# A fifth piece in the streamed weights' buffer of a hybrid attention, RWKV-7 and PEER layer

**Profile.** How to read it: one execution, slowest core, us unless ns; L and a number is a source line. 1 busy time by engine, 2 the same in 40 slices (tenths; PEclk the granted TensorE clock), 3 DMA queues, 4 the chain that set the end, 5 groups by cost and what they waited for, 6 DMA issues and landing times. The chain is left out here.

```text
span 3858.6 us, 51050 instructions
## 1 busy us (share of the span) xinstructions
PE 2985.7 (77%) x17733; PEld 1921.7 (50%) x17733; DVE 2780.8 (72%) x5655; ACT 1439.9 (37%) x3929; POOL 1262.9 (33%) x1135
## 2 busy tenths in 40 slices
PE   6857668978888897859688897767687977866676
PEld 5846456655535564537346574544244644432221
DVE  2324887567889788668888796778687784786676
ACT  3212443234365354324453453233442352333232
POOL 0011222122334432323344433334335432434443
PEclk8878778988889998979789998888888789889888
DMA  5377756899989999999999999999899799999998
GB/s 160 125 276 289 280 214 253 317 380 359 408 343 385 386 413 417 409 360 414 361 366 399 416 417 394 418 374 392 334 342 410 312 374 399 410 419 421 413 421 332
DMA packets 262995, 1380.68 MB, mean 358 GB/s; under 512 B 33913, under 2 KB 70521, under 8 KB 126402
## 3 DMA queue, kind: packets, MB, share of 16 engines
q0 software_dynamic: 152064, 1107.36, 70.9%
q1 hardware_dynamic: 110674, 270.07, 18.8%
HBM read 1345.64 MB, written 32.70 MB: 357 GB/s over the span
## 5 line engine op out<-in xcount | busy, mean ns | idle before, releaser
L2077 POOL DMA_INDIRECT ring<-in_uv_dram,expert_id x1056 | 1222.3, 1157 | 2547.6 <-PE acc L2316 1306.0
L2203 DVE CUSTOM_DVE_ANT_0 ring<-ring,h_tile 128x1024 f32<-128x1024 f32 x1056 | 1277.7, 1226 | 368.4 <-DMA ring<-in_uv_dram,expert_id 333.2
L2316 PE MATMUL acc<-ring,diag 128*128 128x512 f32 (+1 forms) x2472 | 1312.0, 673 | 290.3 <-ACT diag L2281 217.4
L2316 PEld LDWEIGHTS acc<-ring,diag 128*128 128x128 f32 (+1 forms) x2472 | 490.0, 209 | 899.4 <-issue 498.2
L2102 DVE SCALAR_TENSOR_TENSOR y_dve<-ring,weights,y_dve 128x1024 f32<-128x1024 f32 x429 | 550.1, 1282 | 42.3 <-ACT weights L2269 25.3
L2263 ACT ACTIVATE acts<-dots 128x2 f32<-128x2 f32 x528 | 107.2, 203 | 983.1 <-DVE dots L2203 981.1
L816 PE MATMUL front<-hT,weights_in 128*128 128x257 f32 (+6 forms) x1600 | 309.5, 351 | 33.2 <-DVE hT L1582 25.6
L1163 PE MATMUL front<-h2T,weights_in 128*128 128x256 f32 (+2 forms) x1280 | 265.0, 365 | 64.6 <-DMA weights_in<-in_w_all_dram 63.2
L816 PEld LDWEIGHTS front<-hT,weights_in 128*128 128x128 f32 (+2 forms) x1600 | 266.8, 192 | 88.7 <-DVE hT L1582 28.8
L1163 PEld LDWEIGHTS front<-h2T,weights_in 128*128 128x128 f32 x1280 | 230.9, 209 | 116.2 <-issue 93.5
L2281 ACT ACTIVATE diag<-ident,weights 128x128 f32<-128x128 f32 x593 | 221.7, 391 | 108.7 <-PE acc L2316 81.9
(11 more groups left out here) (332 smaller groups left out, 3491.1 us busy)
## 6 DMA issues: line engine op xcount, KB each, us to landing
weights_in<-in_w_all_dram SPq DMA_DIRECT2D x340, 512.0 KB, 9.1
ring<-in_uv_dram,expert_id POOLq DMA_INDIRECT x1056, 13.0
s_unit<-score_rows SPq DMA_DIRECT2D x66, 128.0 KB, 10.4
score_rows<-score_out SPq DMA_DIRECT2D x64, 128.0 KB, 8.6
sub_keys<-in_sub_keys_dram SPq DMA_DIRECT2D x5, 1024.0 KB, 18.9
h_tile<-in_final_g_dram SPq DMA_DIRECT2D x9, 512.0 KB, 7.9
x_rows<-in_x_dram SPq DMA_DIRECT2D x8, 512.0 KB, 11.4
x_rows<-x_rows SPq DMA_DIRECT2D x8, 512.0 KB, 7.8
```

Source lines behind the costliest of these rows:

```text
L2077: e.indirect_dma_start(out=self.ring[:, kk % RING, :], out_offset=None, in_=self.i["uv"], in_offset=bass.IndirectOffsetOnAxis(ap=self.idx[ ...
L2203: n = e.tensor_tensor_reduce(part, part, self.hrow[:, m % 2, :], 1.0, 0.0, ALU.mult, ALU.add, self.dot[:, z, k:k + 1])
L2316: z = e.matmul(self.acc[0:n, d, :], self.diag[:, (at - 1) % 4, 0:n], self.ring[:, kk % RING, D + d * 512:D + (d + 1) * 512], start=first, ...
```

**Starting point.**

| what | before |
|---|---|
| time, median of 3 runs | 3851.28 us (3844.05 to 3851.41) |
| profiled execution: its own time, its span | 3860.35 us, 3858.6 us |
| TensorE matmul busy | 2985.7 us, 77% |
| VectorE busy | 2780.8 us, 72% |
| ScalarE busy | 1439.9 us, 37% |
| GpSimd busy | 1262.9 us, 33% |
| moved by DMA | 1380.68 MB, mean 358 GB/s |
| of that the indirect loads of expert rows | 1107.36 MB |
| chain that ended last: expert rows' DMA, streamed weights' DMA | 15%, 4% of the span |

**Task.**

```python
proj = h @ lp["w_in"] + lp["b_in"]
w_log = -jax.nn.softplus(-(lp["w0"] + jnp.tanh(wl) @ lp["w2"]).astype(f32)) - 0.5
a = jax.nn.sigmoid((lp["a0"] + al @ lp["a2"]).astype(f32))
g = jax.nn.sigmoid(gl) @ lp["g2"]
...
merged = gate_a * (att @ lp["w_up_a"]) + gate_b * (rw @ lp["w_up_b"])
x = x + merged @ lp["w_o"]
h2 = rms_norm(x, lp["norm2_g"]).reshape(b * t, D_MODEL)
...
q = (xt @ w_query).reshape(PEER_BLOCK, PEER_HEADS, 2, D_KEY_HALF)
s = jnp.einsum("thcd,hcnd->thcn", q, sub_keys).astype(jnp.float32)
sv, si = lax.top_k(s, PEER_TOPK)
cand_s = (sv[:, :, 0, :, None] + sv[:, :, 1, None, :]).reshape(PEER_BLOCK, PEER_HEADS, n_cand)
best_s, best_pos = lax.top_k(cand_s, PEER_TOPK)
...
u = expert_u[idx]
v = expert_v[idx]
act = jax.nn.gelu(jnp.einsum("thkd,td->thk", u, xt).astype(jnp.float32), approximate=False)
return jnp.einsum("thk,thkd->td", (gate * act).astype(v.dtype), v)
```

**Change tried.** The buffer of streamed weights has five places in place of four, so that piece n is loaded when piece n - 5 has been used, and there is a fifth semaphore for it. The first five pieces are issued at the very start, ahead of the load of the token columns. Of the 4 KB per partition that it takes, `w2a2` and `g2` give the room by moving down to where a spacer stood (the spacer behind them shrinks from 1256 to 240 floats), and the table of 256 candidates lies in the first half of the one-hot table, which is written only after the candidates have been read. Neither move changes an instruction, its operands' shape or a wait.

```diff
-WBUF = 4
+WBUF = 5
...
-        self.cand = sb("cand", P, TOPK * TOPK)
...
         self.hot = sb("hot", P, 2, TOPK, TOPK)
+        self.cand = self.hot[:, 0, :, :].rearrange("p a b -> p (a b)")
...
-                s1("space_1", P, 1256)
                 self.w2a2 = s1("w2a2", LW + LA, NP4, P)
                 self.g2 = s1("g2", LG, NP4, P)
+                s1("space_1", P, 1264 - 2 * NP4 * P)
...
-            ch(e.tensor_tensor(self.cand[:].rearrange("p (a b) -> p a b", a=TOPK),
+            ch(e.tensor_tensor(self.cand.rearrange("p (a b) -> p a b", a=TOPK),
...
-            ch(e.max(out=self.bs[:, 0:8], in_=self.cand[:]))
+            ch(e.max(out=self.bs[:, 0:8], in_=self.cand))
```

More of the change, by code:

```diff
@@ L2146, in pairs @@
                 e.wait_ge(self.exp_by, u)
-            ch(e.max(out=self.bs[:, 0:8], in_=self.cand[:]))
+            ch(e.max(out=self.bs[:, 0:8], in_=self.cand))
             ch.settle()
-            ch(e.max_index(out=self.bp[:, 0:8], in_max=self.bs[:, 0:8], in_values=self.cand[:]))
-            ch(e.match_replace(out=self.cleft, in_to_replace=self.bs[:, 0:8], in_values=self.cand[:],
+            ch(e.max_index(out=self.bp[:, 0:8], in_max=self.bs[:, 0:8], in_values=self.cand))
+            ch(e.match_replace(out=self.cleft, in_to_replace=self.bs[:, 0:8], in_values=self.cand,
                                imm_value=-3.0e38))
```

**Outcome.** Run time went down by 0.79%.

| | before | after |
|---|---|---|
| time, median of 5 runs each | 3851.28 us (3841.74 to 3858.98) | 3817.95 us (3816.24 to 3825.87) |
| ratio | | 0.9921, 95% interval 0.9908 to 0.9934 |
| profiled execution, span | 3858.6 us | 3816.2 us |

The kernel became faster by 0.79%, 30 us (3851.28 x 0.0079; the two medians differ by 33). The two profiled executions differ by 42.4 us, since that of before lay 9 us above its median. Differences between the two traces are therefore somewhat larger than those of the medians.

What follows compares the result with a forecast made beforehand. The prediction took the DMA engines to bound the kernel from its middle on. It summed 3851 + 3 (start) - 7 (first block) - 5 (small gaps) = 3842 us, between 3815 and 3864 us in 8 cases of 10.

Steps and rivals of the forecast that it cites:

- the waits for weights in the first block: First block's queries and w_o multiplication: 22.7 us of waits on the path, where a fifth load in flight helps, 7 us less.
- 3 us lost at the start: Kernel start: one more 512 KB piece goes ahead of the token columns, at 194 GB/s costing 2.7 us.
- four fifths of the trip: First block's 35 us stretch: five pieces for each trip in place of four, so 35 / 5 = 7 us less.
- the remaining 144 us of waits: Mostly where DMA is full: earlier weight loads take time from expert rows; only small gaps around fences filled, 5 us gained.
- the mean of 0.99 between 2000 and 2500 us: DMA engines' share there, at 403 GB/s, taken to show that they bound the kernel from its middle on.
- the moves of the low-rank weights and of the candidates cost nothing: Both tables: moving them should cost nothing, as VectorE already reads and writes both in its own order.
- the way to the other side: Four later blocks, full stretches: fifth load crowds rows' loads, 68 loads each delaying 0.07 us; 19 us lost, about 3866 us.

**Why the prediction was right in direction and too small.**

**The main cause.** The fifth place gains because one more piece of w_o or of the queries is in SyncE's queue ahead of a large load of another kind (up to 2 MB of x rows and sub_keys in the stretch of w_o, 1 MB of the next block's token columns in the queries). TensorE then waits less for a piece (for all pieces 81.7 us in place of 120.5), its sums of expert rows behind that matmul run earlier, the ring's places come free and their row loads are issued earlier, and the DMA engines run dry less. With the fifth place given to these 24 pieces of each block alone the kernel took 3817.4 us, ratio 0.9906, the whole gain (full change: 0.9921). With four places and only the sub_keys load moved behind the last four pieces of w_o and the first four of the queries it ran at 0.9947, and with only the column load moved behind the query pieces at 0.9974: together 30 us, as much as the full change. This shows that the order in the queue costs that much with four places. That the fifth place gains by it alone is inferred from the traces and from the run with these 24 pieces: the two moves in one kernel, and five places with both loads moved, were not tried. DMA work was 3473 us in both traces, idle DMA time 386 us before and 343 us after.

**Point by point.**

- That the waits for weights in the first block are of use, as no expert work runs beside them: right that they are of use, wrong in the reason, and mis-sized. The prediction had 7 us won less 3 us lost at the start, net 4. With five ahead in the first block alone the kernel gained 12.7 us (0.9967). In the trace of the full change the start cost 1.3 us at the first projection matmul, the w_o stretch of the first block gave 2.8 us and its queries 11.3 us. The 7 us came from "four fifths of the trip" over 35 us with DMA at 0.42, yet the 17.3 us of waits of the query matmuls stand between 264 and 295 us, when the expert stage has begun and its first ten row loads fill the DMA engines (share 1.02 between 260 and 281 us). The stretch with the low share was taken for the one with the waits.
- **The step that failed**: that the remaining 144 us of waits lie where DMA is full, so that an earlier weight load only takes its time from the rows, and 5 us come back. With five ahead in the later blocks alone the kernel gained 23.5 us (0.9939). The DMA engines are full during such a wait, 1.02 and 1.01 in the third block (1648 to 1672 us), and partly idle after it, 0.80 for 26 us, as the ring's loads wait for TensorE. The prediction rested on the mean of 0.99 between 2000 and 2500 us, and this stall lies outside that stretch. The kernel had 386 us of idle DMA time in all, and this was the sum from which to argue. The 144 us were also too many, as they come from a sum that counts a stop of the matmul and of its weight load twice; the matmuls alone waited 120.5 us in the whole kernel.
- That the moves of the low-rank weights and of the candidates cost nothing: right. Alone they ran at 0.9992 (0.9979 to 1.0005).
- That the fifth load might crowd the rows' loads and cost 19 us (the way to the other side): it did not show. The median row load took 12.8 us to landing and 13.0 before.
- The time, 3817.95 us, lies in the lower end of the range given (3815 to 3864), 24 us under the 3842 us forecast.

What stays open: why projection and merge gain nothing. Their waits were small before (16.7 us in the merge's matmuls, 7.6 us in the projection's), and no run gave the fifth place to them alone; that they gain nothing is read from the run that left them out, whose interval (0.9886 to 0.9927) leaves room for some us.

**What to carry to other kernels.**

Where transfers bound a kernel, count the idle time of the DMA engines over the whole span (span x (1 - sum of the queues' shares)) and look for what starts it: in the third block here it came after the wait of an engine that works in program order, and a mean share near 1 of another stretch said nothing of it. A deeper buffer for a stream is one way to bring a piece ahead of a large load in the same queue; putting that load behind the stream's next pieces needs no memory and gave 20 us here, but see what then waits (with the columns moved, TensorE's waits at the fences took back 27 of the 40 us that the weights' waits had fallen by).

**What the runs showed that was not expected.**

- A DMA issue on SyncE is 0.3 us as a rule. Some of those that follow the load of the token columns take far longer, and the engine issues nothing meanwhile. In the first block of the kernel before (SyncE's timeline; start, us, instruction):

```profile
267.05 0.39 SPq L621 DMA_DIRECT2D hT<-in_xT_dram  x1
273.07 8.06 SPq L764 DMA_DIRECT2D score_rows<-score_out  x1
```

In the kernel after the same issue took 12.91 us, and in the kernel before one behind the two loads of the sample attention's cache (1 MB in runs of 512 bytes) took 17.05 us. So such a load delays what is behind it twice: it is slow to land (34.9 us in the median against 9.1 us for a weight piece of half its size), and SyncE is held at an issue behind it. That the short runs are the reason is a guess; no run changed their length.
- Between 1640 and 1672 us of the kernel before, where TensorE stands for 23.5 us, the rows' queue moved 10.91 MB and SyncE's 2.31 MB, and four weight pieces took 30.0 us to landing in the median, against 9.1 us over the whole kernel. So the queue of SyncE moves little while the row loads take four fifths of the bytes, and its order decides what has to wait. That the rows' loads slow it is likely from this, but no run left them out.
